# Gate units, pooling products and a branch unit in a new order around the attention heads

### What does this kernel compute?

```python
h = rmsnorm(x, norm1_g) * (1.0 + s1) + sh1              # s1, sh1, g1, ... from silu(c) @ ada_w + ada_b
z = h @ w_in
u_pool, q, k, v, gate_pool, gate_na = jnp.split(z, SPLIT_POINTS, axis=-1)
# q, k: RMS norm per head, axial rotary; 8 heads of 64; 8 x 16 window and all context keys, one softmax
na = neighbourhood_attention(q_rot, q, k_rot, heads(v), k_ctx, v_ctx, rpb)
pool = pool_mixer(u_pool, pool_w, pool_scale)           # 4 groups: windowed mean minus token, linear, scale
merged = (jax.nn.sigmoid(gate_pool) * (pool @ w_branch_pool)
          + jax.nn.sigmoid(gate_na) * (na @ w_branch_na))
x_new = x + g1 * (merged @ w_out)
h2 = rmsnorm(x_new, norm2_g) * (1.0 + s2) + sh2
x_new = x_new + g2 * sq_relu_mlp(h2, mlp_w1, mlp_w2)    # 1024 -> 4096 -> 1024
```

### What was edited?

Two gate units stand ahead of the first scores and two behind them, and the units between the steps of a pair move with them. The pooling products are made at the first turn of the last pair and wait for 7 exponentials, not 8. The first unit of the pooling branch comes ahead of the last pair's values, in banks 0 and 1. ScalarE and VectorE have their splits, sums and copies in an order to match; on ScalarE the root for q and the load of the Exp table stand behind the first copies of v.

```diff
--- before.py
+++ after.py
@@ -627,7 +627,7 @@
 
         def pool_y():
 
-            pe.wait_ge(exp_done, HEADS)
+            pe.wait_ge(exp_done, HEADS - 1)
             pe.wait_ge(d_ready, NG)
             for g in range(NG):
                 last = mm(bank[0][:, g * P:(g + 1) * P], pool_w[:, g, :],
@@ -678,28 +678,40 @@
             wide(u, own_hi[:, k, :], own_lo[:, k, :], (6, 7), k == 0, k == KD - 1)
 
 
-        gate_unit(0)
-        scores(0)
-        gate_unit(1)
-        for p in range(PAIRS):
-            turn_probs(2 * p)
-            gate_unit(4 * p + 2)
-            turn_probs(2 * p + 1)
-            if p + 1 < PAIRS:
-                scores(p + 1)
-            gate_unit(4 * p + 3)
-            if p == PAIRS - 1:
-                pool_y()
-            values(p)
-            if p + 1 < PAIRS:
-                gate_unit(4 * p + 4)
-                gate_unit(4 * p + 5)
-
-
-        for k in range(NG):
+        def branch_pool(k):
             if k == 0:
                 pe.wait_ge(y_done, NG)
-            wide(U_BP + k, poolT_hi[:, k, :], poolT_lo[:, k, :], (4, 5), k == 0, k == NG - 1)
+            wide(U_BP + k, poolT_hi[:, k, :], poolT_lo[:, k, :], (0, 1), k == 0, k == NG - 1)
+
+
+        gate_unit(0)
+        gate_unit(1)
+        scores(0)
+        gate_unit(2)
+        gate_unit(3)
+        for p in range(PAIRS):
+            last_pair = p == PAIRS - 1
+            turn_probs(2 * p)
+            if last_pair:
+                pool_y()
+                gate_unit(2 * KD - 1)
+            else:
+                gate_unit(4 * p + 4)
+            turn_probs(2 * p + 1)
+            if last_pair:
+                branch_pool(0)
+            else:
+                scores(p + 1)
+                gate_unit(4 * p + 5)
+            values(p)
+            if not last_pair:
+                gate_unit(4 * p + 6)
+            if p < PAIRS - 2:
+                gate_unit(4 * p + 7)
+
+
+        for k in range(1, NG):
+            branch_pool(k)
 
         def by_halves(u0, xh, xl, tiles, half_done, waits=None, begin=True):
 
@@ -857,14 +869,11 @@
         act.wait_ge(w_used, U_Q + 4)
         fn(qn[:, :], bank[5], ACT.Square).then_inc(zsq_done, 1)
         split_to(U_V + 4)
-        act.wait_ge(qk_ms, 2)
-        fn(rt[:, 40:48], ms[:, 40:48], ACT.Sqrt).then_inc(qk_root, 1)
 
         act.wait_ge(h_done, KD)
         for dst, src in ((own_hi, hi_h), (own_lo, lo_h)):
             fn(dst[:, :, :], src[:, :, OWN], ACT.Copy).then_inc(own_copied, 1)
 
-        fn(rt[:, 50:51], ones[:, 0:1], ACT.Exp)
         def v_out(n):
             for t, b in zip(*V_TILES_BANKS[n]):
                 fn(v[:, t, :], bank[b], ACT.Copy).then_inc(v_copied, 1)
@@ -881,6 +890,9 @@
 
         act.wait_ge(va_ps, 1)
         v_out(0)
+        act.wait_ge(qk_ms, 2)
+        fn(rt[:, 40:48], ms[:, 40:48], ACT.Sqrt).then_inc(qk_root, 1)
+        fn(rt[:, 50:51], ones[:, 0:1], ACT.Exp)
         split_to(U_P + 1)
         k_out(0)
         split_to(U_P + 2)
@@ -922,20 +934,20 @@
         exponents(0)
         exponents(1)
         for p in range(PAIRS):
+            if p == 1:
+                gate_out(0, ACT.Copy)
             turned_out(2 * p)
-            split_to(U_GP + 4 * p + 7)
+            if p == PAIRS - 1:
+                act.wait_ge(y_ps, 1)
+                for g in range(NG):
+                    fn(poolT_hi[:, g, :], bank[0][:, g * P:(g + 1) * P], ACT.Copy, scale=pscale[:, g:g + 1])\
+                        .then_inc(y_hi_done, 1)
+            split_to(U_GP + 4 * p + 8)
             turned_out(2 * p + 1)
             if p + 1 < PAIRS:
                 exponents(2 * p + 2)
                 exponents(2 * p + 3)
-            if p == 1:
-                gate_out(0, ACT.Copy)
-            if p + 1 < PAIRS:
                 split_to(U_GP + 4 * p + 10)
-        act.wait_ge(y_ps, 1)
-        for g in range(NG):
-            fn(poolT_hi[:, g, :], bank[0][:, g * P:(g + 1) * P], ACT.Copy, scale=pscale[:, g:g + 1])\
-                .then_inc(y_hi_done, 1)
         fn(gate[0][:, :], gate[0][:, :], ACT.Sigmoid).then_inc(gate_done, 1)
         gate_out(1, ACT.Sigmoid)
         split_to(U_O)
@@ -1206,26 +1218,26 @@
             dve.wait_ge(nat_hi_done, p + 1)
             TT(naT_lo[:, p, :], naT[:, p, :], naT_hi[:, p, :].bitcast(F32), ALU.subtract).then_inc(nat_done, 1)
 
-        split_to(U_GP + 1)
+        split_to(U_GP + 2)
         sum_to(R_BEFORE_HEADS)
         split_to(U_GP + 3)
         soften(0)
         soften(1)
         split_to(U_GP + 4)
         for p in range(PAIRS):
-            invert(p)
             split_to(U_GP + 4 * p + 5)
-            if p + 1 < PAIRS:
-                soften(2 * p + 2)
-                soften(2 * p + 3)
-            split_to(U_GP + 4 * p + 6)
             if p == PAIRS - 1:
                 dve.wait_ge(y_hi_done, NG)
                 for g in range(NG):
                     STT(out=poolT_lo[:, g, :], in0=bank[0][:, g * P:(g + 1) * P], scalar=pscale[:, g:g + 1],
                         in1=poolT_hi[:, g, :].bitcast(F32), op0=ALU.mult, op1=ALU.subtract).then_inc(y_done, 1)
+            invert(p)
+            split_to(U_GP + 4 * p + 6)
+            if p + 1 < PAIRS:
+                soften(2 * p + 2)
+                soften(2 * p + 3)
+            split_to(U_GP + 4 * p + 7)
             take_values(p)
-            split_to(U_GP + 4 * p + 7)
             sum_to(R_BEFORE_HEADS + 2 * p + 1)
             split_to(U_GP + 4 * p + 8)
             sum_to(R_BEFORE_HEADS + 2 * p + 2)
@@ -1235,7 +1247,7 @@
         for half in range(2):
             x = slice(half * HALF, (half + 1) * HALF)
             dve.wait_ge(gate_done, 1)
-            own.done(TT(mtmp[:, x], gate[0][:, x], bank[4 + half], ALU.mult))
+            own.done(TT(mtmp[:, x], gate[0][:, x], bank[half], ALU.mult))
         own.wait()
         split_to(U_O + 1)
         dve.wait_ge(gate_copied, 4)
```

### Where does the old version spend its time?

One profiled execution on the slowest core, in us unless ns is written; L12 is line 12 of the kernel. 1 busy time (PEld: TensorE's weight loads), 2 busy tenths in 40 slices (PEclk: granted clock), 3 DMA queues, 4 the chain that ended last, 5 costly groups with the idle time before them and its releaser, 6 DMA issues.

```text
span 347.2 us, 3859 instructions; the slowest of 8 cores (332.9 to 347.2 us)
## 1 busy us (share of the span) xinstructions
PE 297.5 (86%) x1396; PEld 232.6 (67%) x1396; DVE 279.1 (80%) x400; ACT 195.1 (56%) x253; POOL 16.4 (5%) x32
## 2 busy tenths in 40 slices
PE   0088989897399999968999999699999999997895
PEld 0065766675278889946677776379788888885654
DVE  0677999979999934976898897784999987986882
ACT  3666563258204127157576596912976778667830
POOL 2000000000000000069000000000000000000000
PEclk9999999899768888888888888886799999999999
DMA  6999967799900599599999999639699999999911
GB/s 156 329 345 344 318 223 207 220 244 313 343 38 1 129 307 330 147 299 335 327 332 327 321 317 302 223 72 291 234 295 310 335 334 342 331 334 320 335 41 60
DMA packets 26230, 90.35 MB, mean 260 GB/s; under 512 B 3042, under 2 KB 4194, under 8 KB 26212
## 3 DMA queue, kind: packets, MB, share of 16 engines
q1 hardware_dynamic: 26212, 90.11, 81.2%
HBM read 89.58 MB, written 0.52 MB: 260 GB/s over the span
## 4 chain that ended last, share of the span: by engine, by line
PE 50%; DVE 25%; DMA 16%; ACT 4%; SPq 2%; issue 2%; DVEq 0%; ACTq 0%
PE ps L478 13%; DMA raw<-in_units 13%; PE ps L479 13%; PE ps L480 13%; DVE w_lo L1000 8%; DVE acc L1020 4%; DMA ada_t<-in_ada_t 3%; DVE w_lo L1054 2%; DVE ada_lo L1054 2%; DVE xT L1067 1%; PE ps L746 1%; SPq L390 1%; DVE lo_h L1092 1%; ACT w_hi L813 1%; DVE hi_h L1090 1%
## 5 line engine op out<-in xcount | busy, mean ns | idle before, releaser
L1000 DVE TENSOR_TENSOR w_lo<-raw,w_hi 128x1024 fp32r<-128x1024 f32 x112 | 132.5, 1226 | 14.4 <-ACT w_hi L813 14.1
L813 ACT ACTIVATE w_hi<-raw 128x1024 fp32r<-128x1024 f32 x112 | 115.6, 1059 | 45.2 <-DMA raw<-in_units 45.0
L478 PE MATMUL ps<-w_hi,hi_h 128*128 128x512 f32 x88 | 38.6, 439 | 12.0 <-DVE w_lo L1000 12.0
L1020 DVE SCALAR_TENSOR_TENSOR acc<-ada_r,c_silu,acc 128x1024 f32<-128x1024 f32 x30 | 38.4, 1279 | 2.0 <-DMA ada_r<-in_ada_r 1.0
L479 PE MATMUL ps<-w_hi,lo_h 128*128 128x512 f32 x88 | 37.3, 424 | 0.0
L480 PE MATMUL ps<-w_lo,hi_h 128*128 128x512 f32 x88 | 37.0, 421 | 0.0
L478 PEld LDWEIGHTS ps<-w_hi,hi_h 128*128 128x128 f32 x88 | 18.5, 210 | 18.1 <-DVE w_lo L1000 13.6
L478 PE MATMUL ps<-w_hi,aT_hi 128*128 128x512 f32 x64 | 25.8, 403 | 3.2 <-DVE aT_lo L1318 2.6
L478 PE MATMUL ps<-w_hi,h_hi 128*128 128x512 f32 x64 | 26.2, 410 | 0.0
L479 PE MATMUL ps<-w_hi,h_lo 128*128 128x512 f32 x64 | 25.4, 396 | 0.0
L480 PE MATMUL ps<-w_lo,h_hi 128*128 128x512 f32 x64 | 25.3, 395 | 0.0
(11 more groups left out here) (190 smaller groups left out, 538.3 us busy)
## 6 DMA issues: line engine op xcount, KB each, us to landing
raw<-in_units SPq DMA_DIRECT2D x112, 512.0 KB, 10.7
ada_r<-in_ada_r SPq DMA_DIRECT2D x32, 512.0 KB, 9.5
ada_t<-in_ada_t SPq DMA_DIRECT2D x8, 512.0 KB, 10.4
raw<-in_ada_t SPq DMA_DIRECT2D x8, 512.0 KB, 11.0
xT<-in_xT SPq DMA_DIRECT2D x8, 320.0 KB, 8.2
bias<-in_bias SPq DMA_DIRECT2D x8, 192.0 KB, 9.2
pack<-in_pack SPq DMA_DIRECT2D x1, 771.0 KB, 13.3
xn<-in_x SPq DMA_DIRECT2D x1, 512.0 KB, 14.6
```

The lines of the kernel that those rows point to most:

```text
L478: mm(o, xh, wh, start=first, stop=False)
L813: fn(w_hi[s][:], raw[s][:], ACT.Copy).then_inc(hi_done, 1)
L1000: TT(w_lo[s][:], raw[s][:], w_hi[s][:].bitcast(F32), ALU.subtract).then_inc(lo_done, 1)
L1020: ins = STT(out=acc[:, m, :], in0=src, scalar=c_silu[:, k, 0:1], in1=acc[:, m, :], op0=ALU.mult, op1=ALU.add)
```

### How long did it take before?

| | before |
|---|---|
| median of 3 runs | 347.34 us (346.56 to 350.44) |
| the profiled execution: time, span of its slowest core (6) | 348.95 us, 347.2 us |
| TensorE matmul, weight load busy | 297.5 us (86%), 232.6 us (67%) |
| VectorE, ScalarE, GpSimd busy | 279.1 us (80%), 195.1 us (56%), 16.4 us (5%) |
| DMA | 90.35 MB, mean 260 GB/s |
| spans of cores 0 to 7 | 343.6, 343.9, 342.7, 343.7, 341.6, 332.9, 347.2, 346.9 us |
| their granted clocks | 0.889, 0.884, 0.895, 0.887, 0.970, 0.974, 0.894, 0.892 |

### What was expected?

The prediction took the weight stream, with DMA engines full at 324 GB/s, as the bound. A 1.0 us earlier landing plus perhaps 0.3 us of the merge gave 347.3 - 1.3 = 346.0 us, range 342.6 to 348.8 us for 8 in 10.

### Faster or slower?

Change in run time: +3.4%.

The changed kernel takes 358.5 us (median of 5 runs, 357.39 to 360.65) against 347.34 us (346.56 to 350.44): 1.0335 times as long, interval 1.0291 to 1.038. It is slower by 11.2 us, on the other side of the forecast. The profiled execution took 357.39 us and its slowest core (2) 355.6 us.

A forecast was written before the change was run, and what follows sets the result against it.

The forecast's parts named there:

- I expect the branch units to end some 3 to 4 us earlier: Head stage: removing TensorE's short waits and the pooling detour, with units moved forward, ends the branch units 3 to 4 us earlier.
- the wait for the pooling products' low half: Ahead of the first branch unit: the chain ran through 1.14 us of poolT_lo, a detour the change was to remove.
- The weight stream bounds the kernel more than the engines do.: Where the change acts, 176 to 197.5 us: DMA engines full at 324 GB/s, TensorE busy for 20.76 of 21.50 us.
- Little of that can reach the end.: From the branch units to the end: the output projection waits for its last units' load, so only 1.0 us is won.
- a gain of 1.0 us: Weight stream, 206.5 to 217 us: earlier issues lift 292 to 324 GB/s, so the last output projection units land 1.0 us earlier.
- The way to the other side: ScalarE's extra split delays probT by 3.2 us; lost in two pairs, half carried to the end, this gives 350.5 us.

### Why was the prediction wrong?

The forecast was 346.0 us; measured were 358.5 us, 3.35% above the kernel before.

**The main cause.** The change asks for gate units two places earlier in TensorE's list, but their high and low halves are made in ScalarE's and VectorE's lists behind the heads' own steps. In the first pair ScalarE splits gate unit 4 behind its copy of the first turned probabilities, and TensorE, which asks for that unit right behind this turn, waited 3.00 to 3.12 us on every core; the step from the first pair's scores to the second's went from 8.2 to 14.7 us (1.6 us of it is one gate unit more). In the later pairs gate unit 4p+7 stands ahead of the next pair's turn and scores, and VectorE makes its low half behind the pair's values and a sum; so scores, values, sum, low half, gate unit, turn and scores follow each other in a closed round, with a wait of 1.77 to 1.79 us for that low half in the second step and again in the third, on every core. The head stage grew from 55.4 to 63.3 us. With only the gate units put back it was 57.0 us, TensorE waited for no low half in it, and the kernel was 1.0152 times the one before, not 1.0335. With only the lists ahead of the heads put back the head stage kept 64.7 us and the kernel was 1.0217 times as long. With both put back the head stage was 56.7 us and two executions of the kernel took 349.19 and 352.38 us against 348.39 us for the kernel before (median, beside it). Of the three steps the gate units' places account for the first (8.0 us with them back) and the third (11.7 us, changed 13.4, before 12.0 us), not for the second (15.2 us).

The Trainium skill, "PSUM — Partial Sum Buffer", section "Engine vs sequencer instructions", says that the queues of ScalarE, VectorE and GpSimd are strictly first in, first out, and that TensorE's matmuls start in program order. The traces agree: on core 2 VectorE stood idle for 3.60 us until the second pair's scores came (170.92 us), though ScalarE had the high halves of the next two units ready by 167.28 us; their low halves stand behind the work on those scores in VectorE's list and began at 173.15 and 176.79 us, and TensorE waited 1.78 us for the second.

**"I expect the branch units to end some 3 to 4 us earlier": the step that failed.** It counted TensorE's small gaps (0.4 to 1.7 us each) and the wait for the pooling products' low half as won by moving work forward, and never asked when the low halves of the moved units are made. Those gaps were replaced by waits for w_lo, 7.7 us on the slowest core from 147 to 220 us; the attention branch began 11.2 us later (215.1 against 203.9 us, mean of the cores). The wait for the pooling products' low half did not go away either (0.85 to 1.18 us, before 0.63 to 0.89 us).

**"The weight stream bounds the kernel more than the engines do."** True of the kernel before, at 324 GB/s from 176 to 197.5 us. It was used as a cap on the gain, and it is none on the loss: in the changed kernel the stream ran at 230 GB/s there, with no queue full.

**"Little of that can reach the end."** It was argued for a gain of 1.0 us, and taken to hold for every move of the heads. A loss went through: the first MLP matmul moved from 239.8 to 248.2 us, the mean span by 7.1 us, the time by 11.2 us.

**The way to the other side**, at 350.5 us: one split more ahead of each second turn. It did not happen in the changed kernel, whose four splits there ran without a wait (4.09 us) and where TensorE never waited for the copy behind them. It came up once the gate units were put back: on the core looked at the split waited 2.07 us for its unit, TensorE waited up to 4.24 us for the copy behind it, and the second pair's step took 15.2 instead of 12.4 us. With the lists ahead of the heads back as well that step still took 14.7 us. So the path is real, in one pair and at about the size it was given, and the waits for low halves had covered it. The right direction was there with the wrong mechanism and less than a third of the size.

**What was left out.** The parts ahead of the heads were not costed at all: the root for q behind the first copies of v (VectorE's wait for it 0.27, then 3.21 us), and a second low half ahead of the sums that free the ada_r slots. Alone the root cost nothing measurable (1.0045, 0.9993 to 1.0098) and the split 0.9%. With both in place and the gate units back 1.5% remained, in the stages 3.2 us ahead of the first scores and 1.6 us in the heads, the latter from the second pair's step. The early pooling products and the early branch unit brought 0.7 us in their stage with the two parts undone, and nothing in the changed kernel.

### What carries over to other kernels?

Before moving work forward on one engine, look up where each of its inputs is made in the other engines' lists, and move that too, or count the wait; a unit whose operand is made behind a step that itself waits for this engine closes a round, and here the round cost more (8 us) than the gaps it was to fill (0.4 to 1.7 us each). A saturated stream limits what a faster order can win, not what a slower one can lose. Filler work between dependent steps is filler only while its operands are a step ahead.

### What was not expected of the hardware?

The granted clock goes with a difference in the MLP (about 6 us) nearly as large as what the change did to the heads (7.9 us). In the experiments' runs each core had about full clock early and 0.81 in the MLP, or the reverse. Stage tables of the kernel with the root moved alone, of core 3 and then of core 6 (the clock is the third number from the end):

```profile
100.00:145.00 45.00, 41.19 (x235) 36.08 (x233) 35.16 (x51) 15.78 (x27) 0.45 (x1) 1.00 0.63 200
...
260.00:320.00 60.00, 60.00 (x242) 50.19 (x241) 48.22 (x48) 42.12 (x48) 0.00 (x0) 0.81 0.99 320
```

```profile
100.00:145.00 45.00, 45.00 (x230) 40.23 (x229) 33.71 (x49) 14.32 (x23) 0.00 (x0) 0.83 0.56 184
...
260.00:320.00 60.00, 58.88 (x270) 48.55 (x269) 50.29 (x50) 45.04 (x50) 0.00 (x0) 0.98 0.99 332
```

From its first matmul the MLP took 107.8 to 109.9 us on the cores at 0.81 and 101.2 to 104.0 us on those at 0.98 or 0.99, in all six experiments; in the kernels before and after of the first chip, where the MLP ran at 0.94 to 1.00, 100.6 to 104.7 us. 0.81 stands between TensorE's levels of 1.2 and 2.4 GHz and nearer the upper; 512-column matmuls of the gate units started 0.26 us apart at 0.81 and 0.23 us apart at 1.00. The Trainium skill, "TensorE: Matmul & The Clock Gate", section "Seeing it yourself", names a limit at 13/16 of the clock (0.8125) for a die with three cores at dense matmuls. The level agrees with 0.81. That a whole die is taken does not agree everywhere: in the kernel with the root moved alone cores 2 to 5 had 0.81 in the MLP and cores 0, 1, 6 and 7 had 0.98 or 0.99, two of each die. In all six experiments cores 0 and 1, 2 and 3, 4 and 5, 6 and 7 had the same level within 0.01.
